# The beginning of a streaming encoder kernel: fewer warm-up products, norm rows transposed earlier, another split of the first copies

## The edit

The first run of warm-up products goes from eleven to two, the transposes of the norm rows follow, and then four more warm-up products. The two products after tile 3 are left out; the two after tile 1 stay. The transposes of a tile's last 128 prompt columns now go to the second bank, beside the sample's, so that VectorE copies 384 columns and ScalarE 192. No DMA issue is edited. `CUT` is 384.

```diff
-                nc.scalar.activation(x[:, k, SEQ:TOK], ps[:, 5 + 2 * (k % 2), 0:DEC], ACT.Copy).then_inc(x_tail, 1)
+                nc.scalar.activation(x[:, k, CUT:TOK], ps[:, 5 + 2 * (k % 2), 0:TOK - CUT], ACT.Copy).then_inc(x_tail, 1)
...
-                nc.vector.tensor_copy(x[:, k, 0:SEQ], ps[:, 4 + 2 * (k % 2), :]).then_inc(evacuated, 1)
+                nc.vector.tensor_copy(x[:, k, 0:CUT], ps[:, 4 + 2 * (k % 2), 0:CUT]).then_inc(evacuated, 1)
...
-            keep_warm(11)
+            keep_warm(2)
             pe.wait_ge(ident_in, 16)
             pe.wait_ge(mix_gains_in, 16)
             n = DEPTH * KD
             nc.tensor.transpose(ps[:, 2, 0:n], mix_gain_rows, ident[0:n, 0:n]).then_inc(mix_gains_ps, 1)
+            keep_warm(4)
...
-                    dst = ps[:, b, tok(t)] if t < QT else ps[:, b + 1, 0:P]
+                    dst = ps[:, b, tok(t)] if t < QT - 1 else ps[:, b + 1, P * (t - QT + 1):P * (t - QT + 2)]
...
             for k in range(4):
                 x_tiles(k)
-                if k in (1, 3):
+                if k == 1:
                     keep_warm(2)
```

## The program it belongs to

```python
def rms_norm(x, g):
    y = x * lax.rsqrt(jnp.mean(x * x, axis=-1, keepdims=True) + RMS_EPS)
    return y * g

z = rms_norm(x, g_mix) @ w_in      # x: 576 x 1024, w_in: 1024 x 3584, layer 1
# ... band attention, retention, output projection, SwiGLU, second layer
```

## Where the time went without the edit

| what | us |
|---|---|
| device time, median of three runs | 1430.18 |
| device time of the profiled execution | 1429.94 |
| its span | 1428.2 |
| TensorE busy / VectorE / ScalarE in the span | 1419.7 / 1003.7 / 623.1 |
| TensorE idle before the first product, waiting for the low part of the weights | 0.51 |
| gain rows' DMA, issue and time to landing | 0.83, then 2.1 |
| second quarter of `x_prompt`, issue | 2.25 |
| first weight tile's DMA, issue and time to landing | 1.77, then 6.9 |
| high part of the first weights, ScalarE, start and duration | 11.56, 1.05 |
| low part of the first weights, VectorE, start and duration | 12.63, 1.23 |
| first product of the first unit, start | 13.91 |
| copy of 64 sample columns, ScalarE | 0.20 |
| high part of a tile (576 columns), ScalarE | 0.78 |

### Profiler output for the unedited kernel

One profiled execution on the slowest core, in us unless ns is written; L12 is line 12 of the kernel. 1 busy time (PEld: TensorE's weight loads), 2 busy tenths in 40 slices (PEclk: granted clock), 3 DMA queues, 4 the chain that ended last, 5 costly groups with the idle time before them and its releaser, 6 DMA issues.

```text
span 1428.2 us, 29091 instructions
## 1 busy us (share of the span) xinstructions
PE 1419.7 (99%) x10924; PEld 1378.6 (97%) x10924; DVE 1003.7 (70%) x1946; ACT 623.1 (44%) x1097; POOL 47.0 (3%) x89
## 2 busy tenths in 40 slices
PE   9999999999999999999999999999999999999999
PEld 8998889999999999999999988899999999999998
DVE  6348765879998359995442777567899963699832
ACT  5233444746554125553222244456465531355421
POOL 2001100100000000000010011001000000000000
PEclk9999999999999999999999999999999999999999
DMA  7324421342433323433253253115133332333332
GB/s 225 98 60 122 130 60 49 108 119 61 113 93 95 97 61 90 110 84 102 70 148 89 60 159 89 50 53 162 50 105 97 88 102 61 92 107 97 94 90 75
DMA packets 226511, 136.23 MB, mean 95 GB/s; under 512 B 4776, under 2 KB 220512, under 8 KB 226416
## 3 DMA queue, kind: packets, MB, share of 16 engines
q1 hardware_dynamic: 220240, 113.82, 28.3%
q0 software_dynamic: 5936, 20.82, 4.6%
q10 hardware_dynamic: 240, 0.32, 0.1%
HBM read 122.04 MB, written 8.18 MB: 91 GB/s over the span
## 4 chain that ended last, share of the span: by engine, by line
PE 95%; DVE 3%; issue 1%; ACT 1%; DVEq 0%; ACTq 0%
PE ps L1753 36%; PE ps L2163 34%; PE ps L1900 13%; PE ps L1950 2%; PE ps L1992 1%; PE ps L1972 1%; PE ps L1803 1%; PE ps L2243 1%; DVE sc L1260 1%; PE ps L1811 1%; PE ps L2043 0%; DVE lo_of L1053 0%; PE ps L2070 0%; PE ps L2052 0%; PE ps L1997 0%
## 5 line engine op out<-in xcount | busy, mean ns | idle before, releaser
L1753 PE MATMUL ps<-act,hi_down 128*128 128x288 f32 x1364 | 271.9, 295 | 0.0
L1753 PE MATMUL ps<-mix,hi_of 128*128 128x288 f32 x1216 | 243.8, 296 | 1.1 <-DVE lo_of L1053 0.5
L1753 PEld LDWEIGHTS ps<-act,hi_down 128*128 128x128 f32 x1364 | 218.5, 188 | 0.0
L1900 PE MATMUL ps<-mix,hi_of 128*128 128x288 f32 x1024 | 211.3, 300 | 0.0
L1753 PE MATMUL ps<-act,lo_down 128*128 128x288 f32 x682 | 201.0, 295 | 0.0
L1753 PEld LDWEIGHTS ps<-mix,hi_of 128*128 128x128 f32 x1216 | 194.4, 188 | 2.5 <-DVE lo_of L1053 1.1
L1753 PE MATMUL ps<-mix,lo_of 128*128 128x288 f32 x608 | 179.1, 295 | 0.0
L1900 PEld LDWEIGHTS ps<-mix,hi_of 128*128 128x128 f32 x1024 | 162.6, 188 | 10.4 <-issue 8.0
L1900 PE MATMUL ps<-mix,lo_of 128*128 128x288 f32 x512 | 150.8, 295 | 0.0
L901 ACT ACTIVATE hi_S<-sum_S 128x512 fp32r<-128x512 f32 x176 | 106.8, 630 | 95.6 <-DVE sum_S L1477 94.0
L2163 PE MATMUL ps<-sums_a,hi_A 128*128 128x288 f32 x704 | 142.7, 295 | 0.2
(11 more groups left out here) (272 smaller groups left out, 2706.4 us busy)
## 6 DMA issues: line engine op xcount, KB each, us to landing
raw_of<-in_w_in SPq DMA_DIRECT2D x56, 512.0 KB, 3.7
raw_down<-in_w_down SPq DMA_DIRECT2D x32, 704.0 KB, 4.7
pair_raw<-in_w_gate SPq DMA_DIRECT2D x42, 512.0 KB, 4.0
pair_raw<-in_w_up SPq DMA_DIRECT2D x42, 512.0 KB, 5.3
raw_of<-in_w_out SPq DMA_DIRECT2D x16, 512.0 KB, 4.1
mix<-att POOLq DMA_DIRECT2D x8, 576.0 KB, 5.8
strip_even<-bias_lines POOLq DMA_DIRECT2D x8, 320.0 KB, 5.9
strip_odd<-bias_lines POOLq DMA_DIRECT2D x8, 320.0 KB, 5.4
```

The source lines that it names most:

```text
L1753: last = nc.tensor.matmul(ps[:, bank + half, 0:HALF], weights(w, slot, nk)[:, k, :], tile[:, part, HALF * half:HALF * half + HALF], start= ...
L1900: last = nc.tensor.matmul(ps[:, half_bank(i), 0:HALF], weights(w, n % 2, KD)[:, k, :], mix[:, k, part, HALF * half:HALF * half + HALF], st ...
```

## Forecast, written ahead of the run

Only the first 24 us were taken to matter, with VectorE pacing the first unit and later work shifting. An earlier first product (1.9 us) plus narrower copies (0.8) made 2.7, counted as 2.6: 1427.6 us, range 1426.8 to 1429.5.

## On the chip

New time over old: 0.9982, so close to no change.

The changed kernel takes 1427.30 us (median of 18 runs, 1426.77 to 1428.53) against 1430.09 us for the kernel before (18 runs, 1429.31 to 1430.95): 2.8 us less, a ratio of 0.9982 with a 95% interval from 0.9975 to 0.9989.

The account below looks back on a forecast made before the run.

Parts of the forecast that it names:

- What bounds the end: The change acts in the first 24 us only; from 24.23 TensorE runs without a break and later work just shifts.
- Earlier transposes: Behind the shortened warm-up, the prompt's first transposes start near 7.0 us instead of 9.08, about 2.1 us earlier.
- What ScalarE's larger first copies give back: Before the first product, ScalarE's larger copies lose some 0.2 us, so that product starts about 1.9 us earlier.
- VectorE's pace in the first unit: From first product to 24.23, VectorE sets the pace; six narrower copies save 0.13 to 0.15 us each, 0.8 in all.
- The sum: Over the first 24 us, 1.9 + 0.8 = 2.7 us gained, 2.6 of it counted, giving 1427.6 us.
- The way to the other side: TensorE idles before the second quarter, its clock falls, first-unit passes double: about 1431.0 us; slower by over 0.2%: chance 0.04.

## Afterwards

### Why the prediction was right in its mechanism and its sum, with two small terms off

The main cause of the gain is the shorter warm-up together with the narrower copies on VectorE, and the two add up within the scatter of the runs. With the warm-up part alone, and the copies as before, the kernel took 1428.56 us, 1.35 less than before. With the copies alone, and the warm-up as before, it took 1428.81, 1.10 less. The interval of that last run doesn't exclude that nothing changed, but its trace shows a gain of 0.81 us between the first product and the second unit. Both together took 2.8 less (1427.30 against 1430.09).

- **What bounds the end.** The prediction held that only the start of the second unit's products matters, that TensorE runs without a break from there on and that all later work shifts. It shifts, though TensorE still waits there for 1.5 us in all, before as after: from there to the end of the span it is 1403.97 us before and 1404.00 after, and between 1403.95 and 1404.12 in every other kernel tried. The start moved from 24.23 to 21.90.
- **Earlier transposes: right in kind, a little too early.** The prediction said that the eleven first products outlast the landing of the data, that the twelve passes left would end near 6.9 and the transposes start near 7.0, 2.1 us earlier than the 9.08 before. In the trace of the change they start at 7.52, 1.56 us earlier; with the warm-up part alone at 7.28, and with all six products ahead of the norm rows at 7.23. The term that was too small is the length of the shortened warm-up. Twelve passes at the 0.43 us estimated for a slow one make 5.16, which from 1.73 gives 6.89 and leaves nothing for the norm rows. In the trace of the change all twelve were slow and did start 0.43 us apart, but the first of each run took 0.58 to the next start and the last 0.63 to its end: the four and the eight took 2.07 + 3.71 = 5.78 us, and the norm rows 0.21. With all six products in one run, the twelve took 5.41. With the warm-up part alone the eight took only 3.04, as the last were fast; there it was the sample's rows, landing at about 7.2, that held the transposes, a wait that the prediction did not count.
- **What ScalarE's larger first copies give back: nothing, where 0.2 us was predicted.** From the first transposes to the first product it took 4.83 us before (9.08 to 13.91), 4.87 after and 4.81 with the copies alone. ScalarE's copy grew from 0.20 to 0.31 us in the chain, while VectorE's two copies ahead of it shrank from 1.30 to 1.05. The two misses go against each other: the first product was predicted 1.9 us earlier and came 1.52 earlier in the trace of the change, 1.83 with the warm-up part alone and 1.87 with all six products ahead of the norm rows. That 1.9 is so nearly met in the last two is in part luck, as the too short estimate for the warm-up is made up by a loss of 0.2 us that did not come.
- **VectorE's pace in the first unit: right.** Predicted were 0.13 to 0.15 us for each of six copies, 0.8 in all. The copy went from 0.60 to 0.47 us in the chain, and the time from the first product to the second unit from 10.32 to 9.51, by 0.81. ScalarE's copy of 192 columns (0.31 us) and its high part (0.78) stayed within the shorter period of 1.19, as said.
- **The sum.** Predicted were 2.6 us and 1427.6; the traces show 2.33 in the span, the medians 2.8 and 1427.30. The range of 1426.8 to 1429.5 holds the time. That the single traces show less fits the slow warm-up of the profiled execution, which at 1427.94 us was one of the longer ones of the changed kernel.
- **The way to the other side: it did not happen.** The prediction feared that TensorE would stand idle for over a microsecond before the second quarter of the prompt and lose its clock. The two products after tile 1 filled most of that time: the wait was 0.30 us long, and the ten transposes behind it took 1.31 us, as the first ten of the kernel before did. With the warm-up part alone the wait was 0.92 us and they took 1.31 as well. Even where TensorE did run slowly in the first unit, with every warm-up product left out, the kernel took 1428.68 us, not the 1431.0 that the prediction gave for it: the slow pace was over after two tiles.

Some pieces of the change do no work that shows. With all six products ahead of the norm rows' transpose the kernel took 1427.25 us, so the rows' place is indifferent, as VectorE takes them up only at 6.36. Without the four products behind the norm rows it took 1427.52. And the two products after tile 3 stood in a wait of TensorE: with them the engine was idle for 0.51 us there, without them for 1.02, until the low part of the first weights is done. Their removal wasn't tried by itself.

### What to carry to other kernels

A warm-up is sized against two things at once: the landing of the data that it bridges, and the pace of the work behind it. Here a warm-up of 12 passes in front instead of 22, without the two products after tile 3, gained 1.35 us. With 4 passes in front (1427.52 us) the kernel did as well as with 12 (1427.30) within the scatter of the runs; both had four more passes after the second tile. With none at all, in front or after that tile, it was 1.4 us slower, and which of the two places matters was not tried. Where two engines take turns, as VectorE and ScalarE do here, moving a quarter of one engine's columns to the idler one paid in full (0.81 us), as the idler one stayed within the new period. Read the periods of all engines in the stage before choosing how much to move: here TensorE, at 1.34 us a tile against VectorE's new 1.19, had only 0.19 us of its lead left at the last tile.

### What the runs showed of the hardware

TensorE's step to its faster pace does not come at a fixed place. It shows in the passes of the warm-up, whose duration falls from 0.63 to 0.38 us. In three kernels whose passes up to there were the same, the first shorter pass began at 4.88 (the copies alone), 6.16 (the kernel before) and 6.59 us (all six products ahead of the norm rows). So the same 22 passes took 6.74 us in one trace and 7.26 in another, and the same 4 + 8 passes took 2.07 + 3.04 = 5.11 us in one and 2.07 + 3.71 = 5.78 in another. This moves the second unit by some tenths of a microsecond from one execution to the next; how much of the spread of 1.8 us between the runs of the changed kernel it makes was not measured. The Trainium skill says in "TensorE: Matmul & The Clock Gate", Part 1 (The HAM clock gate), that the transition varies by 500 ns either way from run to run. These traces agree that it varies but show more, 1.7 us between the earliest and the latest of the three.

The granted clock in the views of stretches was 1.00 throughout, also where the six passes of a tile took 1.57 us in place of 0.80. For stretches this short at the start, the durations of like instructions are what shows the clock.
